# State passes of a gated-DeltaNet encoder block: loads in four parts, stores by pair of tiles, output ring of four

**Trace summary.** The page is one execution under the profiler, slowest core; times in us unless marked ns, Lnnn a source line. Parts: engine busy times, 40 slices in busy tenths (PEclk is TensorE's granted clock), DMA queues, the critical chain, the costliest instruction groups (busy, mean ns, idle before and its releaser), DMA issues. The chain is left out here.

```text
span 2957.1 us, 39080 instructions
## 1 busy us (share of the span) xinstructions
PE 2803.2 (95%) x16295; PEld 2391.5 (81%) x16295; DVE 1578.8 (53%) x2220; ACT 923.6 (31%) x1237; POOL 330.8 (11%) x429
## 2 busy tenths in 40 slices
PE   6999999999995878899999999999999999999998
PEld 5878888878784877788888888888888888888787
DVE  4656747998693544677756441434334334433732
ACT  4675443124432333444432221311111111111321
POOL 0000110000005656100024001100000000000300
PEclk8999999999997989999999999999999999999999
DMA  6136975225657665201038431111111111110221
GB/s 202 54 94 168 234 210 180 81 81 173 156 163 239 195 161 150 73 34 46 25 124 268 180 127 36 36 42 37 36 36 36 43 36 36 36 38 29 62 60 52
DMA packets 296974, 300.86 MB, mean 102 GB/s; under 512 B 54918, under 2 KB 250064, under 8 KB 296032
## 3 DMA queue, kind: packets, MB, share of 16 engines
q1 hardware_dynamic: 289008, 262.13, 30.2%
q0 software_dynamic: 7792, 36.24, 3.8%
HBM read 206.32 MB, written 85.44 MB: 99 GB/s over the span
## 5 line engine op out<-in xcount | busy, mean ns | idle before, releaser
L176 ACT ACTIVATE w_hi<-w_stage 128x1024 fp32r<-128x1024 f32 x149 | 157.4, 1057 | 904.4 <-PE psum L1764 874.4
L1764 PE MATMUL psum<-x_hi,w_hi 128*128 128x512 f32 (+1 forms) x1536 | 387.7, 361 | 8.8 <-issue 4.7
L1764 PE MATMUL psum<-x_lo,w_hi 128*128 128x512 f32 (+1 forms) x1536 | 384.6, 359 | 0.0
L1764 PE MATMUL psum<-x_hi,w_lo 128*128 128x512 f32 (+1 forms) x1536 | 383.6, 358 | 0.0
L714 PE MATMUL psum<-u_hi,w_hi 128*128 128x512 f32 (+1 forms) x1272 | 341.6, 377 | 18.5 <-DVE w_lo L185 10.9
L2044 DVE TENSOR_TENSOR tail_h<-tail_h,psum 128x1280 f32<-128x1280 f32 x136 | 201.9, 1486 | 248.6 <-PE psum L1764 248.6
L714 PE MATMUL psum<-u_lo,w_hi 128*128 128x512 f32 (+1 forms) x1272 | 318.8, 359 | 0.0
L714 PE MATMUL psum<-u_hi,w_lo 128*128 128x512 f32 (+1 forms) x1272 | 317.7, 358 | 0.0
L1764 PEld LDWEIGHTS psum<-x_hi,w_hi 128*128 128x128 f32 x1536 | 256.2, 189 | 54.3 <-issue 9.9
L1764 PEld LDWEIGHTS psum<-x_lo,w_hi 128*128 128x128 f32 x1536 | 256.1, 189 | 45.8
L1764 PEld LDWEIGHTS psum<-x_hi,w_lo 128*128 128x128 f32 x1536 | 255.9, 188 | 45.6
(11 more groups left out here) (224 smaller groups left out, 3748.0 us busy)
## 6 DMA issues: line engine op xcount, KB each, us to landing
w_stage<-in_w_in_dram SPq DMA_DIRECT2D x53, 512.0 KB, 5.1
w_stage<-in_w_up_dram SPq DMA_DIRECT2D x32, 512.0 KB, 4.1
w_stage<-in_w_down_dram SPq DMA_DIRECT2D x32, 512.0 KB, 3.8
dc_rows<-rows_gc_beta SPq DMA_DIRECT2D x40, 256.0 KB, 6.3
gates<-pj_out SPq DMA_DIRECT2D x16, 640.0 KB, 4.2
at_q_in<-at_qk SPq DMA_DIRECT2D x8, 1280.0 KB, 6.5
dn_o<-st_ob SPq DMA_DIRECT2D x160, 64.0 KB, 2.1
tail_g<-gates SPq DMA_DIRECT2D x16, 640.0 KB, 6.3
```

Source lines behind the costliest of these rows:

```text
L176: e.activation(self.hi[:, J % 2, :] if out is None else out, src, ACT.Copy).then_inc(self.high_done, 1)
L1764: ins = e.matmul(acc_chunk(core, t % 2, c), wt[:, k, cols], x(k)[:, n0:n1], start=(k == 0 and n == 0), stop=(k == n_k - 1 and n == 2))
```

**Starting point.**

| | before |
|---|---|
| median of 3 runs | 2955.06 us (2955.05 to 2958.39) |
| profiled execution, its own time | 2958.9 us |
| its span in the profile | 2957.1 us |
| PE busy | 2803.2 us (95%) |
| DVE busy | 1578.8 us (53%) |
| ACT busy | 923.6 us (31%) |
| POOL busy | 330.8 us (11%) |
| DMA | 300.86 MB, mean 102 GB/s |
| first and last copy into `st_ob` | 917.6 and 1217.3 us |

**Reference program.**

```python
def step(state, inp):
    qd_i, aqk_i, u_i, w_i, kd_i, gl_i = inp
    v_new = u_i - jnp.einsum("bhck,bhkv->bhcv", w_i, state)
    o = jnp.einsum("bhck,bhkv->bhcv", qd_i, state) + jnp.einsum("bhcs,bhsv->bhcv", aqk_i, v_new)
    state = state * jnp.exp(gl_i)[..., None, None] + jnp.einsum("bhck,bhcv->bhkv", kd_i, v_new)
    return state, o
...
o_dn = rms_norm(o_fwd + o_bwd, dn_out_norm) * jax.nn.silu(dn_z...)
```

**Change tried.** The loads of a pair are issued in four parts, one after each unit's stores, for the pair two ahead: part 0 and part 1 are the five inputs of direction 0 and 1, part 2 and 3 the inverses (`u_b`) of direction 0 and 1. Before, all 14 were issued after the fourth unit's stores, for the pair three ahead, and the first pairs and the attention inputs ahead of the first unit; the attention inputs now come in the place of a pair's parts in units 32 to 35. The outputs lie in DRAM by pair, `[NT, P, 2, VH * P]`, so that a unit is stored in two transfers of 128 KB in place of four of 64 KB. The ring has four buffers in place of three.

```diff
-    UNITS, LOADS, RING, OUTS, DEPTH = NT * QKH, 14, 4, 3, 3
+    UNITS, LOADS, RING, OUTS, DEPTH = NT * QKH, 14, 4, 4, 3
...
-                def load(it):
-                    z = it % DEPTH
-                    if it >= DEPTH:
-                        e.wait_ge(updated[1], QKH * (it - DEPTH + 1))
-                    load_state_inputs(e, it, (qT[z], k[z], v[z], decay[z], aqk[z], None), src, landed[z])
-                    if it < DEPTH:
-                        e.wait_ge(S.zeroed, it)
-                    load_state_inverses(e, it, u_b[z], d_u, landed[z])
-
-                for it in range(1, DEPTH):
-                    load(it)
-                d_q, d_keys, d_values = at_src
-                for h in range(2):
-                    e.dma_start(q_in[:, h].bitcast(F32), d_q[h].rearrange("n p t -> p n t")).then_inc(S.at_landed, 16)
-                e.dma_start(k_in[:, :, :].bitcast(F32), d_keys[0].rearrange("n p t -> p n t")).then_inc(S.at_landed, 16)
-                e.dma_start(v_in[:, :, :], d_values[:, :, 0:P]).then_inc(S.at_landed, 16)
+                def load(it, part):
+                    z, d = it % DEPTH, part % 2
+                    if part < 2:
+                        if it >= DEPTH:
+                            e.wait_ge(updated[1], QKH * (it - DEPTH + 1))
+                        load_state_inputs(e, it, d, (qT[z], k[z], v[z], decay[z], aqk[z]), src, landed[z])
+                    else:
+                        if it < DEPTH:
+                            e.wait_ge(S.zeroed, it)
+                        load_state_inverses(e, it, d, u_b[z], d_u, landed[z])
...
+                for part in range(4):
+                    load(1, part)
                 for n in range(UNITS):
                     it, g = divmod(n, QKH)
                     e.wait_ge(o_out[1], n + 1)
-                    for d in range(2):
-                        for h in range(2):
-                            row = tile_at(it, d) * P + CH * h
-                            e.dma_start(dst[d, row:row + CH, 2 * g * P:(2 * g + 2) * P],
-                                        ob[half(1 - h), n % OUTS, own_d(d), :].rearrange("p h v -> p (h v)")).then_inc(stored[n % OUTS], 16)
-                    if g == QKH - 1 and it + DEPTH < NT:
-                        load(it + DEPTH)
+                    for h in range(2):
+                        e.dma_start(dst[it, half(h), :, 2 * g * P:(2 * g + 2) * P],
+                                    ob[half(1 - h), n % OUTS].rearrange("p (d h) v -> p d (h v)", d=2)).then_inc(stored[n % OUTS], 16)
+                    if it + 2 < NT:
+                        load(it + 2, g)
+                    elif it + 2 == NT:
+                        load_attention(g)
...
-                    load(i, a[i % 3], d_on[0, own(i), :])
+                    load(i, a[i % 3], d_on[i, :, 0, :])
...
-                    load(i, b[i % 2], d_on[1, own(i), :])
+                    load(i, b[i % 2], d_on[NT - 1 - i, :, 1, :])
...
-        d_on = scratch("dn_o", [2, TOK, VH * P])
+        d_on = scratch("dn_o", [NT, P, 2, VH * P])
```

More of the change, by code:

```diff
@@ L599, in _ @@
                         heads_are_stored(e)
-                        load_state_inputs(e, 0, first, state_src, S.first_landed)
+                        for d in range(2):
+                            load_state_inputs(e, 0, d, first[0:5], state_src, S.first_landed)
                         e.wait_ge(S.first_zeroed, 1)
                         e.wait_ge(S.u_stored, 32 + 32 * SPLIT)
-                        load_state_inverses(e, 0, first[5], d_u, S.first_landed)
+                        for d in range(2):
+                            load_state_inverses(e, 0, d, first[5], d_u, S.first_landed)
                 for p in range(2):
@@ L1034, in state_inputs, with load_state_inputs, load_state_inverses @@
     return (t("qT", [QKH, P]), t("k", [QKH, P]), t("v", [VH, P]), t("decay", [VH, P]), t("aqk", [VH, CH]), t("u_b", [VH, P]))
-def load_state_inputs(e, it, bufs, src, signal):
-    qT, k, v, decay, aqk, _ = bufs
+def load_state_inputs(e, it, d, z_in, src, signal):
+    qT, k, v, decay, aqk = z_in
     d_qT, d_k, d_v, d_decay, _, d_aqk = src
-    for d in range(2):
[L1042 to L1055, removed]
-        for h in range(2):
-            own = slice(CH * h, CH * h + CH)
-            e.dma_start(u_b[own, d, :, own], d_u[d, i, :, own, :].rearrange("n s t -> s n t")).then_inc(signal, 16)
+    i = it if d == 0 else NT - 1 - it
+    tok = slice(i * P, (i + 1) * P)
+    e.dma_start(k[:, d].rearrange("p g c -> p (g c)"), d_k[tok, :]).then_inc(signal, 16)
+    e.dma_start(v[:, d].rearrange("p n c -> p (n c)"), d_v[tok, :]).then_inc(signal, 16)
+    e.dma_start(qT[:, d], d_qT[:, :, tok].rearrange("g p t -> p g t")).then_inc(signal, 16)
+    e.dma_start(decay[:, d].rearrange("p n t -> p (n t)"), d_decay[d, i].rearrange("n t -> (n t)").partition_broadcast(P)).then_inc(signal, 16)
+    e.dma_start(aqk[:, d].rearrange("p n t -> p (n t)"), d_aqk[i, d]).then_inc(signal, 16)
+def load_state_inverses(e, it, d, u_b, d_u, signal):
+    i = it if d == 0 else NT - 1 - it
+    for h in range(2):
+        own = slice(CH * h, CH * h + CH)
+        e.dma_start(u_b[own, d, :, own], d_u[d, i, :, own, :].rearrange("n s t -> s n t")).then_inc(signal, 16)
 def phase_delta(core, cols, first, src, dst, at_src):
@@ L1110, in _, with load_attention @@
             def _(e):
-                def load(it):
-                    z = it % DEPTH
-                    if it >= DEPTH:
-                        e.wait_ge(updated[1], QKH * (it - DEPTH + 1))
-                    load_state_inputs(e, it, (qT[z], k[z], v[z], decay[z], aqk[z], None), src, landed[z])
-                    if it < DEPTH:
-                        e.wait_ge(S.zeroed, it)
-                    load_state_inverses(e, it, u_b[z], d_u, landed[z])
-                for it in range(1, DEPTH):
-                    load(it)
-                d_q, d_keys, d_values = at_src
-                for h in range(2):
-                    e.dma_start(q_in[:, h].bitcast(F32), d_q[h].rearrange("n p t -> p n t")).then_inc(S.at_landed, 16)
-                e.dma_start(k_in[:, :, :].bitcast(F32), d_keys[0].rearrange("n p t -> p n t")).then_inc(S.at_landed, 16)
-                e.dma_start(v_in[:, :, :], d_values[:, :, 0:P]).then_inc(S.at_landed, 16)
+                def load(it, part):
[8 more added lines that the diff above has]
+                        load_state_inverses(e, it, d, u_b[z], d_u, landed[z])
+                def load_attention(part):
+                    d_q, d_keys, d_values = at_src
+                    if part < 2:
+                        e.dma_start(q_in[:, part].bitcast(F32), d_q[part].rearrange("n p t -> p n t")).then_inc(S.at_landed, 16)
+                    elif part == 2:
+                        e.dma_start(k_in[:, :, :].bitcast(F32), d_keys[0].rearrange("n p t -> p n t")).then_inc(S.at_landed, 16)
+                    else:
+                        e.dma_start(v_in[:, :, :], d_values[:, :, 0:P]).then_inc(S.at_landed, 16)
+                for part in range(4):
+                    load(1, part)
                 for n in range(UNITS):
@@ L1129, in _ @@
                     e.wait_ge(o_out[1], n + 1)
-                    for d in range(2):
-                        for h in range(2):
-                            row = tile_at(it, d) * P + CH * h
-                            e.dma_start(dst[d, row:row + CH, 2 * g * P:(2 * g + 2) * P],
-                                        ob[half(1 - h), n % OUTS, own_d(d), :].rearrange("p h v -> p (h v)")).then_inc(stored[n % OUTS], 16)
-                    if g == QKH - 1 and it + DEPTH < NT:
-                        load(it + DEPTH)
+                    for h in range(2):
+                        e.dma_start(dst[it, half(h), :, 2 * g * P:(2 * g + 2) * P],
[4 more added lines that the diff above has]
+                        load_attention(g)
                 for r in range(OUTS):
-                    e.wait_ge(stored[r], 64 * len(range(r, UNITS, OUTS)))
+                    e.wait_ge(stored[r], 32 * len(range(r, UNITS, OUTS)))
                 e.wait_ge(S.at_landed, 64)
@@ L1283, in output @@
                     if step == 0 and n >= OUTS:
-                        e.wait_ge(stored[n % OUTS], 64 * (n // OUTS))
+                        e.wait_ge(stored[n % OUTS], 32 * (n // OUTS))
                     for d in range(2):
```

**Predicted.** The prediction took ScalarE's waits for output buffers still being stored, with TensorE idle behind them, to bound the state passes. It summed 2955 - 67 (stalls) - 1 (last stores) + 4 (late inputs) = 2891 us, range 2884 to 2911.

**Effect.** New time over old: 0.9782, so faster.

| | before | after |
|---|---|---|
| median | 2955.72 us (4 runs, 2955.05 to 2958.39) | 2894.25 us (4 runs, 2887.96 to 2896.84) |
| profiled execution | 2958.9 us, span 2957.1 us | 2893.09 us, span 2891.3 us |
| unit 1 to unit 38 of the state passes | 284.92 us | 217.59 us |
| end of the state passes (table load of the attention) | 1222.49 us | 1155.88 us |
| from there to the end of the span | 1734.6 us | 1735.4 us |

The ratio is 0.9782, with a 95% interval of 0.977 to 0.9794: 61.5 us less by the medians, 65.8 us by the two spans. The difference of the profiles lies in the state passes: they end 66.6 us sooner, and what follows them takes 0.8 us longer.

The account below looks back on a forecast made before the run.

Parts of the forecast that it names:

- The main cause: State passes: ScalarE's copies wait for a buffer still being stored, 63.3 us in eight waits; TensorE stands still 49.8 us.
- There are eight waits because of the block after every fourth unit: State passes: SyncE issues fourteen loads in one go after every fourth unit, ahead of the next unit's stores; hence eight waits.
- All eight waits go, and that is worth 67.3 us: State passes, units 1 to 38: 284.92 us against 37 x 5.88 = 217.6; all eight waits expected to go, 67.3 us with restarts.
- Everything in the phase is on the path: State passes: nothing overlaps the phase, so all 67.3 us of stalls count in the kernel's time.
- Three reasons: Loads and stores: at most two or five loads before a store, halved store issues, one more unit of time (17.6 us).
- The stores queue behind the issuing, and then behind some 4 MB: SyncE's queue in the state passes: the next unit's stores wait for the fourteen loads' issuing, then for some 4 MB.
- The term for late inputs: Last inverses of a pair, wanted by GpSimd: landing in 3 to 5 us; 0 to 2 us a pair charged, about 4 us in all.
- The margin: Last inverses of a pair: they leave SyncE about a unit and a half before GpSimd wants them.
- the 1 us that was forecast for earlier last stores: End of the state passes: fewer store issues end the last stores about 1 us sooner.
- The way to a slower kernel: Rival: inputs so late that each of eight pairs waits 10 us, 80 us for the 67 removed, 2967 us; slower 0.02.

Follow-up runs that it names:

- second comparison: The changed kernel, unaltered, run again beside new runs of the kernel before (median 2957.05 us of 7): 2894.29 us, ratio 0.9785.

**Why the prediction was right.**

**The main cause.** SyncE issues loads and stores in one order, and the kernel before put fourteen loads, 12.5 us of issuing, in front of the stores of the next unit. A buffer then came free 17.2 us after its copies where three buffers leave 10.3 us. ScalarE waited for output buffers, 63.3 us in eight waits, and TensorE stood still behind it. With only the order of the loads changed (four parts, two pairs ahead, the attention inputs last), the kernel took 2891.06 us beside 2959.69 us for the kernel before, and ScalarE waited for no store. That is the whole gain of the change, which took 2894.25 us beside 2955.72 us.

**"There are eight waits because of the block after every fourth unit" holds for seven.** The longest, 16.9 us, is the first one: in front of the first unit's stores stood not a block but 32 loads, those of two pairs and the attention inputs, whose issuing ended only at 936.82 us, where the unit had been copied by 924.45. The change removed that wait too, by moving most of these loads.

**"All eight waits go, and that is worth 67.3 us" was right.** It came from 37 steps between units: 284.92 us against 37 undisturbed steps of 5.88 us. The changed kernel made these 37 steps in 217.59 us, which is 37 x 5.88 = 217.6. Reading the price from the steps was better than adding the waits: less the 1.09 us that ScalarE idles in any step, the eight waits are 54.6 us. The other 12.7 us are in the eight steps that follow a wait, 6.8 to 8.2 us long in place of 5.88 (slower restarts, below).

**"Everything in the phase is on the path" was right.** The phase ended 66.6 us sooner (1222.49 to 1155.88), and from there to the end both profiles need the same, 1734.6 and 1735.4 us. TensorE was busy in all 215.3 us of the steady part.

**Three reasons were given where one was needed.** The forecast credited the parts, the halved number of stores and the fourth buffer together. Alone, the parts saved 68.6 us, the fourth buffer 48.1 us and two stores a unit 21.4 us: these are ways of curing the same lateness, and don't add. Taking the fourth buffer out of the changed kernel left it at 2894.41 us, beside 2894.29 us.

**"The stores queue behind the issuing, and then behind some 4 MB" was right in its first half.** With ScalarE issuing the stores on its own queue, two a unit, and the blocks of loads left as they were, the kernel took 2894.34 us beside 2959.69 us, and the only wait for a store was 1.4 us. Two stores a unit without the move to ScalarE gave 2938.29 us. The data of a block do delay a store beside them, 6.3 us to landing in place of 2.4, but not beyond what three buffers leave. In the kernel before they mattered mostly in another way: they slow SyncE's issuing, from about 8 us for fourteen loads in parts to 12.5 us in a block. The Trainium skill, page "DMA: Bandwidth & Descriptors", section "Issuing engines are not separate DMA queues", says that starting transfers from several engines saves only the sequencer's time, usually small beside the transfer. The runs here agree with the first part and not with the second: a block took SyncE 12.5 us to issue, its last loads landed in 8.3 us, and moving the stores saved 65.4 us, nearly as much as the new order of the loads (68.6 us).

**The term for late inputs was mis-sized.** 4 us were charged, 0 to 2 us a pair. The landing was as forecast, 3.4 us for an inverse against 8.3 us before. The margin was not: the last inverses were to leave SyncE about a unit and a half (8.8 us) before GpSimd wants them. In the changed kernel's trace they left at 1040.19 us (1038.89 + 1.30) and GpSimd was ready at 1040.60, 0.4 us later:

```profile
1042.41 0.61 POOL L1320 TENSOR_TENSOR st_knb<-first_k,cols 128x256 f32<-128x256 f32 x1 [1.81 <-DMA first_u_b<-dn_u]
...
1046.52 0.74 POOL L1324 TENSOR_TENSOR st_qw<-first_qT,first_decay 128x256 f32<-128x256 f32 x1
...
1050.18 1.06 PE L1200 MATMUL psum<-first_u_b,st_knb 128*128 128x128 f32 x8
```

So GpSimd did wait, 16.2 us in eight pairs, 2.8 us the longest. But TensorE never waited for it after the first unit: the term cost 0 in every trace with parts, even where GpSimd waited 4.4 us (four stores of 64 KB a unit). GpSimd works ahead: in the rows above its last scaling for the unit ended at 1047.26, and TensorE came to the unit at 1050.18, 2.9 us later. So the wait came because the margin was far smaller than forecast, and it cost nothing because of GpSimd's lead over TensorE, which the forecast left out.

**The total came out close partly by luck.** 2955 - 67 - 1 + 4 = 2891 us was forecast, 2894.25 us measured. The mechanism alone, without the wrong 4 us, gives 2887 us. The medians gained 61.5 us and, in a second comparison, 62.8 us, the steps 67.3 us and the profiled spans 65.8 us. From 67.3 to 65.8 the two profiles can be followed: unit 1 came 1.5 us later (923.02 to 924.48), the phase ended 0.7 us sooner after unit 38 (14.55 to 13.81 us), which fits the 1 us that was forecast for earlier last stores, and the rest of the program took 0.8 us longer. Where the other few microseconds are is not settled: no trace shows them in the state passes, and the gains' own intervals, 57.7 to 69.8 us in the second comparison, cover both. In the single executions the time and the granted clock move together, 2954.34 us at 0.978 and 2961.59 us at 0.974 for the kernel before.

**The way to a slower kernel** (each pair waiting 10 us for its inputs, 2967 us) did not happen: the last inverses landed 3.4 us after their issue, and the DMA engines were busy 0.75 of the time.

**What to carry to other kernels.**

When an engine waits for a store or a load, look first at what the issuing engine did just before it: its own timeline shows how long the transfers in front took to issue, and that can be most of the delay. Spread a block of loads between the stores, or put the urgent kind on another engine's queue; either removed it here. A longer ring hides a lateness that stays the same from round to round; where the issuing engine's work per round (25.56 us with four buffers) exceeds the round (23.5 us), the lag grows and the ring only puts the waits off. Price a stall by the distance between steady steps, not by the wait alone.

**What the runs showed of the hardware that was not expected.**

**An issue costs more when much is in flight.** Four loads of 128 KB took SyncE 5.89 us at the end of a block, and 2.70 us in two parts. The DMA engines were busy 0.87 of the time over the block (294 GB/s) and all the time in its last 5.9 us (360 GB/s). The first store behind the block took 3.62 us, an ordinary one 0.6 us. What was moving then was mostly the inverses in short pieces: from 1127.2 to 1132.9 us, 1944 of 2140 packets were under 512 bytes, and the DMA engines moved only 137 GB/s. Whether the number of packets or the bytes slow the issuing, no run here tells.

**A stall of TensorE costs more than itself.** In the kernel before, one stall ran as follows in its timeline:

```profile
975.61 1.16 PE L1160 MATMUL psum<-st_state,st_qw 128*128 128x128 f32 x8
981.21 2.07 PE L1160 MATMUL psum<-st_state,st_qw 128*128 128x128 f32 x8 [4.44 <-ACT st_ob L1287]
...
988.19 2.05 PE L1160 MATMUL psum<-st_state,st_qw 128*128 128x128 f32 x16
```

After 4.44 us of idling, eight products took 2.07 us, where they took 1.16 us before the stall and sixteen took 2.05 us one step later. The stages around it (columns as above, the granted clock third from the end) are:

```profile
969.50:975.00 5.50, 5.50 (x62) 5.09 (x60) 3.21 (x12) 2.51 (x6) 4.45 (x9) 1.00 1.10 346
975.00:980.50 5.50, 1.77 (x22) 1.40 (x16) 2.55 (x10) 0.11 (x1) 4.67 (x8) 0.83 0.64 110
980.50:987.90 7.40, 6.69 (x54) 6.45 (x56) 1.38 (x5) 2.52 (x7) 0.47 (x1) 0.67 0.29 65
```

A granted clock of 0.67 means that TensorE ran at its lower level, 1.2 GHz, for about two thirds of that stretch, and the step after the stall took 7.48 us (980.39 to 987.87) in place of 5.88. With the fourth buffer alone, a wait of ScalarE of 2.0 us left TensorE idle for only 0.26 us and the clock at 1.00, and the next step took 5.49 us (999.35 to 1004.84). The stalls therefore cost 67.3 us for 54.6 us of waiting.
